# Column-tiled gather, first expert in slot order, late value columns, and five side pieces through a tenth buffer

## What was changed

- The gather of an expert multiplies with the selection as the stationary operand, in four groups of 32 columns side by side; the result is copied to SBUF, turned by two transposes, and multiplied by the gain.
- Expert 0's pieces are read in slot order 0 to 5, then 6, 9, 8, 7, 0, 1. The loads go to the slots in the same order as before. All later experts start at slot 2.
- The value columns of the second token tile are projected in a separate run of matmuls into bank 5. The turn of queries and keys goes ahead of the previous pair's values product, and the scores wait for the value copies.
- The embedding piece and the four memory quarters go through slot 9, outside the ring, with waits of their own.

```diff
--- before.py
+++ after.py
@@ -127,12 +127,12 @@
           "w_memq", "w_merge", "w_proj", "w_out_2", "w_ffn_in", "w_ffn_down")
 
 
-FIRST_SLOTS = [6, 0, 1, 2, 3, 9, 8, 4, 5, 7, 0, 1]
-
-
-ROTS = [3, 4, 5, 0]
-LAST_ROT = 1
-TAIL = [(n + LAST_ROT - 3) % SLOTS for n in range(SLOTS)]
+FIRST_SLOTS = [0, 1, 2, 3, 4, 5, 6, 9, 8, 7, 0, 1]
+FIRST_LOADS = [6, 0, 1, 2, 3, 7, 8, 4, 5, 9, 10, 11]
+
+
+ROT = 2
+TAIL = [(n + ROT - 3) % SLOTS for n in range(SLOTS)]
 
 
 def around(rot):
@@ -306,6 +306,8 @@
         ysb = B(D)
         pin = B(NT * PLE, "p (t n) -> p t n", t=NT)
         pT = B(2 * T, "p (k t) -> p k t", k=2)
+        xeS = B(256)
+        assert B.at <= AHEAD
         B = Area()
         sele = B(128, "p (t w s) -> p t w s", t=NT, w=2)
         sele_flat = scr[:, 0:128]
@@ -454,9 +456,9 @@
             sp.dma_start(small[:, :], a["small"]).then_inc(in_mem, 16)
 
 
-            def expert(e, slots):
-
-                for n in range(12):
+            def expert(e, slots, order=range(12)):
+
+                for n in order:
                     s = slots[n]
                     if s == 8:
                         sp.wait_ge(maxA, 2 * PAIRS)
@@ -466,18 +468,29 @@
                         sp.wait_ge(route_ps, 2)
                     r.load(s, whole(s, "experts", e * 12 + n))
 
-            def experts(part, rot):
-                with sp.Fori(0, PARTS[part]) as i:
+            def experts(part, rot, first=0):
+                n = PARTS[part] - first
+                with sp.Fori(0, n) as i:
                     r.enter(i, {s: (2, 2) for s in range(SLOTS)})
-                    expert(i + sum(PARTS[:part]), around(rot))
-                    r.leave(PARTS[part])
-
-            expert(0, FIRST_SLOTS)
-            r.load(2, whole(2, "w_ple_proj", 0))
+                    expert(i + sum(PARTS[:part]) + first, around(rot))
+                    r.leave(n)
+
+            def with_aside(part, quarter):
+
+                expert(sum(PARTS[:part]), around(ROT))
+                if quarter:
+                    sp.wait_ge(mkv_ps, quarter)
+                else:
+                    sp.wait_ge(e_ps, 4)
+                sp.dma_start(*whole(9, "w_mem_kv", quarter)).then_inc(full[9], 16)
+                experts(part, ROT, 1)
+
+            expert(0, FIRST_SLOTS, FIRST_LOADS)
+            sp.wait_ge(h_sb, 1)
+            sp.dma_start(*whole(9, "w_ple_proj", 0)).then_inc(full[9], 16)
             for n in range(4):
-                experts(1 + n, ROTS[n])
-                r.load(ROTS[n], whole(ROTS[n], "w_mem_kv", n))
-            experts(5, LAST_ROT)
+                with_aside(1 + n, n)
+            experts(5, ROT)
 
 
             r.renamed(TAIL)
@@ -616,12 +629,13 @@
             def projected(j):
 
                 for t in range(NT):
-                    act.wait_ge(zA_ps, j * 2 + t + 1)
+                    act.wait_ge(zA_ps, j * 3 + t + 1)
                     act.activation(zA[:, t, 0:384], bank[t][:, 0:384], ACT.Copy, scale=rst[:, t:t + 1]).then_inc(zA_sb, 1)
 
             def projected_v(j):
-                for t in range(NT):
-                    act.activation(zA[:, t, 384:512], bank[t][:, 384:512], ACT.Copy, scale=rst[:, t:t + 1]).then_inc(vA_sb, 1)
+                act.activation(zA[:, 0, 384:512], bank[0][:, 384:512], ACT.Copy, scale=rst[:, 0:1]).then_inc(vA_sb, 1)
+                act.wait_ge(zA_ps, j * 3 + 3)
+                act.activation(zA[:, 1, 384:512], bank[5][:, 0:P], ACT.Copy, scale=rst[:, 1:2]).then_inc(vA_sb, 1)
 
             def pooled(j):
                 act.wait_ge(poolA_ps, j + 1)
@@ -710,7 +724,7 @@
             for t in range(NT):
                 if t:
                     act.wait_ge(e_sq, t)
-                act.activation(junk, uP[:, t, :], ACT.Square, accum_out=sq[:, 24 + t:25 + t]).then_inc(e_sq, 1)
+                act.activation(turned_T[:, KC * T:KC * T + D], uP[:, t, :], ACT.Square, accum_out=sq[:, 24 + t:25 + t]).then_inc(e_sq, 1)
             experts(1)
             for b in range(2):
                 act.wait_ge(mkv_ps, b + 1)
@@ -930,12 +944,18 @@
                             pe.wait_ge(in_w_first, 16)
                         if (j, t) == (0, 0) and k == KC // 2:
                             r.arrived(0, 1)
-                        ins = mm(bank[t], hT[:, k, t * P:(t + 1) * P], w(k), k == 0, k == KC - 1)
+                        n = 384 if t else 512
+                        ins = mm(bank[t][:, 0:n], hT[:, k, t * P:(t + 1) * P], w(k)[:, 0:n], k == 0, k == KC - 1)
                     ins.then_inc(zA_ps, 1)
+                pe.wait_ge(maxA, j * 2)
+                for k in range(KC):
+                    ins = mm(bank[5][:, 0:P], hT[:, k, P:T], w(k)[:, 384:512], k == 0, k == KC - 1)
+                ins.then_inc(zA_ps, 1)
 
             def pair_pool(j):
+                pe.wait_ge(zA_ps, j * 3 + 3)
+                pe.sem_inc(free[j], 1)
                 pe.wait_ge(zA_sb, j * 2 + 2)
-                pe.sem_inc(free[j], 1)
                 for t in range(NT):
                     ins = mm(bank[3][:, 0:T], zA[:, t, 0:P], poolm[:, t, j, :], t == 0, t == NT - 1)
                 ins.then_inc(poolA_ps, 1)
@@ -947,12 +967,14 @@
                         ins = pe.transpose(bank[2][:, m * T + t * P:m * T + (t + 1) * P],
                                            qkn[:, t, m * P:(m + 1) * P], ident)
                 ins.then_inc(qkT_ps, 1)
+
+            def pair_pooled(j):
                 pe.wait_ge(dT_sb, j + 1)
                 mm(bank[3][:, T:2 * T], wp[:, j * P:(j + 1) * P], dT).then_inc(poolY_ps, 1)
 
             def pair_scores(j):
                 pe.wait_ge(qkT_sb, j * 2 + 2)
-                pe.nop(nofuse=True)
+                pe.wait_ge(vA_sb, j * 2 + 2)
                 for t in range(NT):
                     for h in range(2):
                         ins = mm(bank[4 + h][:, t * T:(t + 1) * T], qkT[64 * h:64 * h + 64, 0, t * P:(t + 1) * P],
@@ -981,9 +1003,10 @@
 
             def pair_start(j):
                 pair_pool(j)
+                pair_turn(j)
                 if j:
                     pair_values(j - 1)
-                pair_turn(j)
+                pair_pooled(j)
                 pair_scores(j)
 
             def out_tile(t, h, k0, k1):
@@ -1054,16 +1077,20 @@
             def expert(e, slots, sel=sele):
                 if sel is sele:
                     pe.wait_ge(sele_sb, e)
-                for k in range(KC):
-                    for t in range(NT):
-                        ins = mm(bank[3][:, k * CAP:(k + 1) * CAP], xn[:, t, k * P:(k + 1) * P], sel[:, t, 0, :],
+                for t in range(NT):
+                    for c in range(4):
+                        ins = mm(bank[3][32 * c:32 * c + 32, 0:256], sel[:, t, 0, :], xn[:, t, c * 256:(c + 1) * 256],
                                  t == 0, t == NT - 1)
                 ins.then_inc(xe_ps, 1)
                 for t in range(NT):
                     for c in range(4):
                         ins = mm(bank[2][32 * c:32 * c + 32, t * P:(t + 1) * P], sel[:, t, 1, :], ident)
                 ins.then_inc(gt_ps, 1)
-                pe.wait_ge(xe_sb, e + 1)
+                pe.wait_ge(xe_sb, e * 2 + 1)
+                for b in range(2):
+                    ins = pe.transpose(bank[3][:, 256 + b * P:256 + (b + 1) * P], xeS[:, b * P:(b + 1) * P], ident)
+                ins.then_inc(xe_ps, 1)
+                pe.wait_ge(xe_sb, e * 2 + 2)
                 for n in range(8):
                     s = slots[n]
                     r.arrived(s, 1)
@@ -1081,7 +1108,7 @@
                 pe.wait_ge(gt_sb, e + 1)
                 for c in range(4):
                     ins = pe.transpose(bank[2][:, c * P:(c + 1) * P], hE[:, c * P:(c + 1) * P], ident)
-                    if c == 0:
+                    if c == 0 and slots[7] < SLOTS:
                         ins.then_inc(free[slots[7]], 1)
                 ins.then_inc(ht_ps, 1)
                 pe.wait_ge(ht_sb, e + 1)
@@ -1126,22 +1153,21 @@
             ins.then_inc(pT_ps, 1)
             turn(mx, 0)
             pe.wait_ge(pT_sb, 1)
-            r.arrived(2, 1)
-            wple = slot[2][:, 0:2 * D].rearrange("p (k n) -> p k n", k=2)
+            pe.wait_ge(full[9], 32)
+            wple = slot[9][:, 0:2 * D].rearrange("p (k n) -> p k n", k=2)
             for t in range(NT):
                 for h in range(2):
                     for k in range(2):
                         ins = mm(bank[4 + 2 * t + h], pT[:, k, t * P:(t + 1) * P], wple[:, k, h * 512:(h + 1) * 512], k == 0, k == 1)
                     ins.then_inc(e_ps, 1)
             pe.wait_ge(e_sb, 4)
-            pe.sem_inc(free[2], 1)
             pe.wait_ge(hT_done, 12)
-            experts(1, ROTS[0])
+            experts(1, ROT)
 
             for n in range(4):
-                s, b = ROTS[n], n % 2
-                r.arrived(s, 1)
-                w = slot[s][:, 0:KC * 256].rearrange("p (k n) -> p k n", k=KC)
+                b = n % 2
+                pe.wait_ge(full[9], 16 * n + 48)
```

(13 more changed lines are left out.)

## The program it belongs to

```python
u, q, k, v = split(rms_norm(x) @ w_in)          # four head pairs, 128 columns of each kind
y_pool = multiscale_pool(u, w_pool, pool_scale)
y_attn = neighbourhood_attention(q, k, v, q_norm, k_norm, rpb)
x = x + concat(y_pool, y_attn) @ w_out

def expert_choice_ffn(h, w_router, w_gate, w_up, w_down):   # 16 experts, 32 tokens each
    aff = softmax(h @ w_router)
    gates, idx = lax.top_k(aff.transpose(0, 2, 1), cap)
    xe = h[bidx, idx]                            # the gather: [16, 32, 1024]
    a = jnp.einsum('becd,edf->becf', xe, w_gate) # d 1024, f 2048
    b = jnp.einsum('becd,edf->becf', xe, w_up)
    ye = jnp.einsum('becf,efd->becd', silu(a) * b, w_down)
    return jnp.zeros_like(h).at[bidx, idx].add(ye * gates[..., None])

kv = rmsnorm(mem, g_mem) @ w_mem_kv              # second block's memory, [256, 1024]
```

## Where the time went without the edit

| what | before |
|---|---|
| median of 3 runs | 1786.87 us (1785.11 to 1789.34) |
| the profiled execution, time / span | 1789.68 us / 1787.9 us |
| TensorE busy (matmul) | 1474.4 us, 82% |
| VectorE / ScalarE busy | 316.9 us, 18% / 187.4 us, 10% |
| mean granted TensorE clock, as a share of full speed | 0.901 |
| HBM read | 515.50 MB |
| chain that ended last, by engine | PE 54%, DMA 40%, DVE 2% |
| 130 to 140 us: PE busy, granted clock, DMA share | 1.63 us, 0.56, 0.97 |
| 140 to 150 us | 9.07 us, 0.50, 0.07 |
| 150 to 160 us | 10.00 us, 0.92, 0.53 |
| 160 to 170 us | 8.42 us, 1.00, 1.00 |

### Profiler output for the unedited kernel

The page is one execution under the profiler, slowest core; times in us unless marked ns, Lnnn a source line. Parts: engine busy times, 40 slices in busy tenths (PEclk is TensorE's granted clock), DMA queues, the critical chain, the costliest instruction groups (busy, mean ns, idle before and its releaser), DMA issues.

```text
span 1787.9 us, 19882 instructions
## 1 busy us (share of the span) xinstructions
PE 1474.4 (82%) x8016; PEld 824.6 (46%) x8016; DVE 316.9 (18%) x782; ACT 187.4 (10%) x509; POOL 34.7 (2%) x96
## 2 busy tenths in 40 slices
PE   7987767777767766777677669999999999999998
PEld 3443322132213221322132215878777888577775
DVE  2332111111110111011101102344344010200001
ACT  2230100000000000000000001133233000100000
POOL 1110000000000000000000000000000000000000
PEclk9998988788788888878888879999999999999999
DMA  9456999999999999999999993132130346134431
GB/s 399 203 234 276 426 428 429 428 428 428 429 428 427 428 429 428 428 428 428 428 427 429 428 429 158 60 109 108 50 156 24 124 170 238 56 118 164 172 156 47
DMA packets 41112, 517.66 MB, mean 290 GB/s; under 512 B 4592, under 2 KB 5616, under 8 KB 8048
## 3 DMA queue, kind: packets, MB, share of 16 engines
q1 hardware_dynamic: 39152, 513.98, 68.8%
q10 hardware_dynamic: 1920, 3.11, 0.5%
HBM read 515.50 MB, written 1.05 MB: 289 GB/s over the span
## 4 chain that ended last, share of the span: by engine, by line
PE 54%; DMA 40%; DVE 2%; issue 1%; ACT 1%; POOL 0%; SPq 0%; ACTq 0%; POOLq 0%; DVEq 0%; PEldq 0%
PE ps L894 52%; DMA ring<-in_experts 40%; PE ps L1246 1%; PE ps L900 1%; DVE turned_T L1494 1%; ACT xn L766 0%; DVE scr L1603 0%; DMA vecs<-in_vecs 0%; POOL misc L549 0%; DVE xn L1727 0%; ACT scr L772 0%; PE ps L947 0%; SPq L179 0%; ACT scr L620 0%; PE ps L1340 0%
## 5 line engine op out<-in xcount | busy, mean ns | idle before, releaser
L894 PE MATMUL ps<-ring,scr 128*32 128x512 f32 (+1 forms) x3200 | 550.6, 749 | 219.1 <-DMA ring<-in_experts 212.0
L894 PEld LDWEIGHTS ps<-ring,scr 128*32 128x32 f32 (+1 forms) x3200 | 133.3, 131 | 594.6 <-DMA ring<-in_experts 344.0
L894 PE MATMUL ps<-turned_T,ring 128*128 128x256 f32 (+2 forms) x1984 | 385.2, 364 | 7.4 <-PE ps L894 3.3
L894 PEld LDWEIGHTS ps<-turned_T,ring 128*128 128x128 f32 (+1 forms) x1984 | 335.2, 186 | 58.0 <-issue 14.9
L894 PE MATMUL ps<-scr 128*128 128x512 f32 (+10 forms) x640 | 161.0, 411 | 20.1 <-DVE scr L1603 13.0
L894 PE MATMUL ps<-ring,turned_T 128*128 128x512 f32 (+2 forms) x576 | 173.1, 459 | 2.3 <-DVE turned_T L1494 1.4
L894 PEld LDWEIGHTS ps<-ring,turned_T 128*128 128x128 f32 x576 | 99.6, 192 | 71.2 <-issue 64.3
L894 PEld LDWEIGHTS ps<-scr 64*128 64x128 f32 (+4 forms) x640 | 84.3, 176 | 97.4 <-issue 53.0
L1606 DVE TENSOR_TENSOR x<-x,ps 128x512 f32<-128x512 f32 x64 | 44.0, 687 | 261.2 <-PE ps L894 261.2
L894 PE MATMUL ps<-scr,xn 128*128 128x32 f32 x512 | 69.7, 299 | 12.9 <-PE ps L894 6.6
L894 PEld LDWEIGHTS ps<-scr,xn 128*128 128x128 f32 x512 | 67.8, 217 | 23.6 <-issue 22.3
(11 more groups left out here) (239 smaller groups left out, 641.0 us busy)
## 6 DMA issues: line engine op xcount, KB each, us to landing
ring<-in_experts SPq DMA_DIRECT2D x188, 2048.0 KB, 23.8
ring<-in_w_ffn_in SPq DMA_DIRECT2D x11, 2048.0 KB, 8.8
ring<-in_w_merge SPq DMA_DIRECT2D x8, 1536.0 KB, 6.2
ring<-in_w_ffn_down SPq DMA_DIRECT2D x11, 1024.0 KB, 4.8
ring<-in_w_out SPq DMA_DIRECT2D x4, 2048.0 KB, 23.5
ring<-in_w_ml SPq DMA_DIRECT2D x4, 2048.0 KB, 7.8
ring<-in_w_nsa SPq DMA_DIRECT2D x4, 2048.0 KB, 7.9
ring<-in_w_proj SPq DMA_DIRECT2D x8, 1024.0 KB, 6.1
```

The costliest lines, as they stand in the source:

```text
L894: return pe.matmul(o, l, rr, start=start, stop=stop)
```

## Forecast, written ahead of the run

From 155 us to the last expert piece the weight stream was taken to bound the kernel. The sum was 1786.9 - 1.0 (attention) + 0 (stream start) = 1786 us; the forecast was 1786.3 us, range 1781.5 to 1792.

## Measured

About level: a run takes 0.34% less time than it did.

| what | before | after |
|---|---|---|
| median | 1786.94 us (1785.11 to 1790.05, 7 runs) | 1780.97 us (1778.24 to 1783.70, 7 runs) |
| ratio after to before | | 0.9966, 95% interval 0.9954 to 0.9978 |
| the profiled execution, time / span | 1789.68 / 1787.9 us | 1783.70 / 1781.9 us |
| TensorE busy | 1474.4 us, 82% | 1423.0 us, 80% |
| VectorE / ScalarE busy | 316.9 / 187.4 us | 324.1 / 187.7 us |

The account below looks back on a forecast made before the run.

Parts of the forecast that it names:

- the attention term: Attention stage, before the first gather: 1 us gained in pair 0, 0 counted for pairs 1 to 3.
- The extra matmul cost of the split: Attention pairs: splitting off the value columns adds about 0.3 us of TensorE per pair.
- The forecast's one way to the slow side: Expert 0: shorter gather, clock rises some 4 us later, h_sb later, stream idles longer, 1791 us; chance of slower 0.23.
- The plateau: Expert weight stream at 428 GB/s without gaps: cheaper gathers and a ring free of memory pieces remove nothing there.
- The 192 pieces: Expert stage from 155 us to the last expert piece: 192 pieces of 2 MB at 428 GB/s bound it.
- The start of the expert stage: Expert 0: the stream starts about 5.5 us earlier, then pauses about 5.4 us; net 0 us, within 1.5.
- the pause: Load queue at expert 0: embedding piece waits for h_sb with expert 1 behind it, stopping the stream about 5.4 us.

## Review

### Why the prediction was wrong

The forecast was no change, 1786.3 us within 1781.5 to 1792; the kernel ran 1780.97 us, 6 us faster than before.

**The main cause.** The gain comes from splitting the value columns off the projection of the second token tile, so that queries and keys, on which a chain of small steps hangs, are ready earlier. With the attention part alone the kernel took 1781.57 us against 1786.84 (ratio 0.9969), with the split alone 1781.23 us (0.9971); with the whole change the ratio is 0.9966. With only the turn of queries and keys put ahead of the previous pair's values product the kernel took 1789.05 us; with only the gather, the slot order and the tenth slot it took 1790.38 us. Neither can be told from no change.

**The step that failed** is the sizing of the attention term. The forecast let the query-key chain start 1.7 us earlier, let the value copies take that back in pairs 1 to 3, and counted 1 us for pair 0 and 0 for the others. By the timed medians the attention part is worth 5.3 us (1786.84 to 1781.57). In the profiles of before and after, the first gather starts 4.87 us earlier, at 136.06 instead of 140.93:

- Pair 0, from the first copy out of PSUM to the next projection: 14.02 us before, 11.27 after. Of this, 0.95 us is the scores at the lower clock; the other 1.80 us stands where 1 us was counted. The scores of pair 0 get the whole 1.7 us, as nothing takes any of it back: there is no previous values product, and the value copies are done at 27.57, ahead of the scores at 30.53.
- Pairs 1 to 3: 0.47 us each, 1.4 in all, where 0 was counted. The extra matmul cost of the split was put at 0.3 us a pair. From the start of the projection to the turn of the probabilities, both at full clock, it is 13.92 us after against 13.84 before, 0.08. The value copies did move onto the path, as forecast: the scores now wait on them. But the forecast put their end at 74.4, which is 5.3 us behind the turn of the probabilities at 69.10; they ended 70.04 - 65.34 = 4.70 us behind it, and the scores started 4.85 us behind it instead of 5.40. So the earlier chain gave 0.55 us a pair even with the copies on the path.
- The granted clock, not counted at all: 0.95 us in the scores of pair 0 and 0.64 us in the projection behind them, 1.6 us. Before, TensorE was busy 1.97 us of the four from 28 to 32 us, and from 32 to 36 the clock was 0.57; after, it was busy 2.93 us of the four and the clock stayed at 1.00. Of the five profiles with the old projection four show the scores of pair 0 at about twice their length (1.97 to 2.08 us), of the three with the split none. That shorter waits are what keeps the clock up fits all of these but the fifth, in which TensorE was busy only 1.79 us of the four from 24 to 28 us and the clock stayed at 1.00. It is an inference from eight profiles, not a proof.

These add up: 1.80 + 1.4 + 1.6 = 4.8 us. The first two, 3.2 us, are the same in both profiles that have the split and the new order; the third depends on the execution. A single pair of traces could have misled here: an execution with the attention code as before, but at full clock from the start and through pair 0, began its first gather at 136.75. That the gain is the split's rests on the timed medians. The forecast's one way to the slow side used a clock that rises late; the same clock, staying up in attention, was not weighed as a way to the fast side.

**What was right.** The plateau can't be moved by cheaper gathers: the rate is 427 to 430 GB/s in both, and 50 us less TensorE work bought nothing there. (The 192 pieces that the forecast counts from 155 us on include ten of expert 0 that were loaded before; it is 182, and the sum doesn't use the number.) The start of the expert stage came out nearly as laid out: the first refill was forecast 7.7 us behind the gather and came at 7.63; the embedding piece 22.7 us behind it, and came at 21.4; the pause was put at 5.4 us and was 3.5. Its net, forecast as 0 within 1.5 us, was 0.98 us in the traces; the first refill came 5.3 us earlier against the gather, which less the pause would be 1.8, and the 0.9 us between are not traced. The load queue now waits, ahead of the embedding piece, until expert 0's gate and up products are combined. That this stop makes the kernel dependent on expert 0's clock shows too: two profiles with the attention part as before reached that operation 17.9 and 18.0 us behind the start of the gather and were 2.8 to 2.9 us shorter up to the last expert addition than the changed kernel, which reached it at 20.6.

**What the order change costs.** With the split in both, a pair takes 19.46 us with values ahead of the turn and 19.83 with the turn first, since values then delay ScalarE's copies, which the scores need. Over three pairs that is 1.1 us by the traces, too little for the timed runs to tell apart (1781.23 and 1781.57 us).

**What stays open.** Gather, slot order and tenth slot without the attention part spread from 1781.56 to 1794.21 us, the whole change only from 1778.24 to 1783.70. With the embedding piece moved behind four pieces of expert 1 the spread was 5.5 us, so the stop is likely involved. Neither profile of that half caught a long execution; both were quick ones, in which the experts took 3.8 to 3.9 us less than before. The forecast's way to the slow side, a clock that rises later behind a shorter gather so that the stream idles, to 1791 us, would fit the seven of twelve executions at 1789.22 us or above, but no profile shows it. In the four profiles with the new gather the clock was back some 3 to 4 us behind the gather's start in three and 9 in one, with the old gather 9.5 to 12.3.

### What to carry to other kernels

When a product feeds a long chain of small steps on other engines, make the columns that the chain needs first and let the rest of the product cover the chain: making 384 of 512 columns first cost 0.08 us a pair, and with the split alone a later pair took 0.84 us less. Where the next copies then become the last wait, look at what stands ahead of them before reordering; here the reordering gave 0.37 us back. A wait put at the head of a queue that issues loads in program order holds all loads behind it (3.5 us without transfers here), and moving it back can make its consumer wait instead (8.45 us here): measure both sides. And when two traces differ in the granted clock, compare them stretch by stretch at the same clock: here the clock alone moved the start of the first gather by 4.2 us, nearly as much as the change.

### What the runs showed of the hardware

- Where the lower clock falls differs between executions of the same code. The rows of the first projection were spaced 0.85 us for the first four to five microseconds in some profiles, 1.2 GHz, and 0.43 us from the first row in others, so its first tile took 9.2 to 9.7 us or 7.2. Profiles of before and after both had the long form, so their comparison isn't touched; the execution with the attention part alone had the short one, which is why its gather began 2.3 us earlier than the changed kernel's. The Trainium skill, TensorE: Matmul & The Clock Gate, Part 1, says that "the default state is throttled, and activity releases the throttle", and that the number of matmuls at the lower clock differs from run to run; the profiles agree with both.
- After the routing, where TensorE stood for most of 9 us, the whole gather ran at the lower level in all eight profiles (1.93 to 1.94 us in its new form, 7.03 to 7.04 in the old); the clock came back some 3 to 12 us after its start, and the first refills moved with it (12.3 to 13.8 us behind the gather's start with the old gather, 5.8 to 6.0 in three profiles with the new one and 7.6 in the fourth, where the clock came back last).
- The stretch behind the experts, whose work is the same in all kernels, took 712.1 to 713.3 us in three profiles and 714.9 to 715.2 in the five others. In the 70 us behind the last addition the mean granted clock was 0.95 to 0.97 in the three and 0.94 in the five. Single executions of one kernel can so differ by 3 us here, besides 2.3 us at the start and 1.6 in pair 0.
- The gather in column groups is 3.8 times as fast at full clock (4.10 us before for expert 1, 1.07 after). The Trainium skill, TensorEngine Tiling (Array Packing), When to Use Tiling, gives four column tiles for a stationary operand 32 wide, and the trace comes near that factor. But the two forms differ in more than the tiles: the old one had 32 matmuls of 32 moving columns at 0.128 us each, every one with a load of 128 x 128 weights, the new one 16 of 256 columns. How much of the factor is the tiles' own isn't shown. It bought no time, as the stage waits for transfers.
